# Expert passes over 96 token slots instead of 128 in a mixture-of-experts layer

## The diff under test

`SLOTS = 96` replaces 128 as the number of slots of a pass. Stationary operands, transposes, copies, gather and store are cut to 96 columns or rows; `EXTRA`, the most further passes that can be needed, goes from 3 to 5; and the tables for further passes count two levels (over 96 and over 192 tokens) instead of one.

```diff
+SLOTS = 96
-    EXTRA = (2 * T) // (P + 1)
+    EXTRA = (2 * T) // (SLOTS + 1)
...
-                pool.indirect_dma_start(xg[:], None, h_rows[:, :], bass.IndirectOffsetOnAxis(rows_at[:, 0:1], 0)).then_inc(xg_ready, 16)
+                pool.indirect_dma_start(xg[0:SLOTS, :], None, h_rows[:, :], bass.IndirectOffsetOnAxis(rows_at[0:SLOTS, 0:1], 0)).then_inc(xg_ready, 16)
...
-                            act.activation(eT_hi[:, 0:w, :], YB[:, 3, 0:P * w].rearrange("p (f t) -> p f t", f=w), ACT.Copy).then_inc(eT_hi_ready, 1)
+                            act.activation(eT_hi[:, 0:w, 0:SLOTS], YB[:, 3, 0:SLOTS * w].rearrange("p (f t) -> p f t", f=w), ACT.Copy).then_inc(eT_hi_ready, 1)
...
-            step(dve.tensor_scalar(over[:, 0, :], WB[2][:, 0:NE], float(P), None, ALU.is_gt))
+            for level in range(2):
+                ins = dve.tensor_scalar(over[:, level, :], WB[2][:, 0:NE], float(SLOTS * (level + 1)), None, ALU.is_gt)
+            step(ins)
...
-                    step(dve.tensor_tensor_scan(rank[:, 0, :], ones[:, 0:NE], over[:, 0, :], 0.0, ALU.mult, ALU.add))
-                    step(dve.tensor_tensor(pick, rank[:, 0:1, :].broadcast_to(shape3), number[:], ALU.is_equal))
-                    step(dve.tensor_tensor(pick, pick, over[:, 0:1, :].broadcast_to(shape3), ALU.mult))
+                    step(dve.tensor_tensor_scan(flat(11, 1), ones[:, 0:2 * NE], flat(10, 1), 0.0, ALU.mult, ALU.add))
+                    step(dve.tensor_tensor(either, flat(11, 1).unsqueeze(1).broadcast_to(shape4), number[:], ALU.is_equal))
+                    step(dve.tensor_tensor(either, either, flat(10, 1).unsqueeze(1).broadcast_to(shape4), ALU.mult))
+                    step(dve.tensor_reduce(beyond, either[:, :, NE:], AX, ALU.add))
+                    step(dve.tensor_tensor(pick, pick, either[:, :, NE:], ALU.add))
...
-                            pe.matmul(bank, xs_hi[:, k0 + k, :], hi[:, k, :], start=start, stop=False)
+                            pe.matmul(bank, xs_hi[:, k0 + k, 0:SLOTS], hi[:, k, :], start=start, stop=False)
...
-                                    ins = pe.matmul(YB[:, half, :], a[:, f, :], w[:, k, HALF * half:HALF * (half + 1)],
+                                    ins = pe.matmul(YB[0:SLOTS, half, :], a[:, f, 0:SLOTS], w[:, k, HALF * half:HALF * (half + 1)],
...
-                            ins = pe.transpose(YB[:, 3, P * f:P * (f + 1)], eact[:, P * f:P * (f + 1)], ident[:])
+                            ins = pe.transpose(YB[:, 3, SLOTS * f:SLOTS * (f + 1)], eact[0:SLOTS, P * f:P * (f + 1)], ident[0:SLOTS, 0:SLOTS])
...
-                                ins = pe.transpose(WB[2 * g][:, P * k:P * (k + 1)], xg[:, P * (4 * g + k):P * (4 * g + k + 1)], ident[:])
+                                ins = pe.transpose(WB[2 * g][:, SLOTS * k:SLOTS * (k + 1)], xg[0:SLOTS, P * (4 * g + k):P * (4 * g + k + 1)], ident[0:SLOTS, 0:SLOTS])
```

More of the change, by code:

```diff
@@ L157, in trunk @@
         meta = sb("meta", [P, 1 + EXTRA + 1], I32)
-        number = sb("number", [P, EXTRA, NE])
         idle = sb("idle", [P, 64])
@@ L227, in trunk @@
         eT_lo = se("eT_lo", [P, 4, P], F32R)
-        sel = se("sel", [P, TT, P], F32R)
+        sel = se("sel", [P, TT, SLOTS], F32R)
         selT = se("selT", [P, T], F32R)
@@ L236, in trunk @@
         started = se("started", [P, 3])
-        rout = se("rout", [P, 24, TT, NE])
+        rout = se("rout", [P, 18 + 2 * EXTRA, TT, NE])
         before = se("before", [P, P])
@@ L241, in trunk @@
         picked_r = se("picked_r", [P, 4])
+        number = se("number", [P, EXTRA, 2 * NE])
         s4.close()
@@ L512, in _ @@
             pool.memset(gate_of[:, ITEMS, :], 0.0).then_inc(consts_ready, 1)
-            for k in range(EXTRA):
-                pool.memset(number[:, k, :], float(k + 1)).then_inc(consts_ready, 1)
             for l in range(L):
@@ L559, in _ @@
                               allow_small_or_imprecise_dtypes=True).then_inc(consts_ready, 1)
+                    for k in range(EXTRA):
+                        pool.memset(number[:, k, :], float(k + 1)).then_inc(consts_ready, 1)
                 pool.wait_ge(normed, TT * (2 * l + 2))
@@ L578, in store_rows @@
                 pool.wait_ge(dest_ready, i + 1)
-                pool.indirect_dma_start(y_rows[:, :], bass.IndirectOffsetOnAxis(dest_at[:, i % 2:i % 2 + 1], 0), h[:, i % 2, :], None).then_inc(y_stored, 16)
+                pool.indirect_dma_start(y_rows[:, :], bass.IndirectOffsetOnAxis(dest_at[0:SLOTS, i % 2:i % 2 + 1], 0), h[0:SLOTS, i % 2, :], None).then_inc(y_stored, 16)
             def load_rows(t):
@@ L935, in _ @@
                 act.wait_ge(gathered, g + 1)
-                act.activation(xs_hi[:, 4 * g:4 * g + 4, :], YB[:, 2 + g, :].rearrange("p (k j) -> p k j", k=4), ACT.Copy).then_inc(
+                act.activation(xs_hi[:, 4 * g:4 * g + 4, 0:SLOTS], YB[:, 2 + g, 0:4 * SLOTS].rearrange("p (k j) -> p k j", k=4), ACT.Copy).then_inc(
                     [xs_half_ready, xs_hi_ready][g], 1)
@@ L940, in xs_half @@
                 act.wait_ge(xg_turned, count)
-                act.activation(xs_hi[:, 4 * g:4 * g + 4, :], WB[2 * g].rearrange("p (k j) -> p k j", k=4), ACT.Copy).then_inc(
+                act.activation(xs_hi[:, 4 * g:4 * g + 4, 0:SLOTS], WB[2 * g][:, 0:4 * SLOTS].rearrange("p (k j) -> p k j", k=4), ACT.Copy).then_inc(
                     [xs_half_ready, xs_hi_ready][g], 1)
             def y_part():
-                act.activation(y_hi, YB[:, 0:2, :].rearrange("p a c -> p (a c)"), ACT.Copy, scale=slot_gate[:]).then_inc(y_hi_ready, 1)
+                act.activation(y_hi[0:SLOTS], YB[0:SLOTS, 0:2, :].rearrange("p a c -> p (a c)"), ACT.Copy, scale=slot_gate[0:SLOTS]).then_inc(y_hi_ready, 1)
             def expert(i, prev, stored=True):
@@ L958, in expert @@
                                 act.wait_ge(y_stored, 16 * (prev - 1))
-                            act.activation(h[:, prev % 2, :], YB[:, 0:2, :].rearrange("p a c -> p (a c)"), ACT.Copy,
-                                           scale=slot_gate[:]).then_inc(y_hi_ready, 1)
+                            act.activation(h[0:SLOTS, prev % 2, :], YB[0:SLOTS, 0:2, :].rearrange("p a c -> p (a c)"), ACT.Copy,
+                                           scale=slot_gate[0:SLOTS]).then_inc(y_hi_ready, 1)
                         else:
@@ L976, in expert @@
                             w = 512 if c < EC - 1 else 256
-                            act.activation(eg[:, 0:w], WB[c % 2][:, 0:w], ACT.Silu).then_inc(egate_ready, 1)
+                            act.activation(eg[0:SLOTS, 0:w], WB[c % 2][0:SLOTS, 0:w], ACT.Silu).then_inc(egate_ready, 1)
             def next_two(i):
@@ L999, in _ @@
                     act.wait_ge(y_half_done, last + 1)
-                act.activation(y_hi[:, HALF * half:HALF * (half + 1)], YB[:, half, :], ACT.Copy, scale=slot_gate[:]).then_inc(end_hi, 1)
+                act.activation(y_hi[0:SLOTS, HALF * half:HALF * (half + 1)], YB[0:SLOTS, half, :], ACT.Copy, scale=slot_gate[0:SLOTS]).then_inc(end_hi, 1)
             preload(ACT.Sqrt)
@@ L1547, in _ @@
             dve.tensor_tensor(lead[:, :, 0], lead[:, :, 5], rstd[:], ALU.mult).then_inc(lead_ready, 1)
-            dve.wait_ge(consts_ready, 6 + EXTRA)
+            dve.wait_ge(consts_ready, 6)
             dve.wait_ge(choice_ready, 1)
@@ L1553, in _ @@
             for t in range(TT):
-                ins = dve.tensor_scalar(sel[:, t, :], slot_no[:], place[:, t, 0:1], None, ALU.is_equal)
+                ins = dve.tensor_scalar(sel[:, t, :], slot_no[:, 0:SLOTS], place[:, t, 0:1], None, ALU.is_equal)
             ins.then_inc(sel_ready, 1)
@@ L1580, in select @@
                 for t in range(TT):
-                    ins = dve.tensor_scalar(sel[:, t, :], slot_no[:], cur[:, t:t + 1], None, ALU.is_equal)
+                    ins = dve.tensor_scalar(sel[:, t, :], slot_no[:, 0:SLOTS], cur[:, t:t + 1], None, ALU.is_equal)
                 ins.then_inc(sel_ready, 1)
             def take_picked(bank):
-                dve.tensor_copy(picked_r[:], bank[:, 0:4]).then_inc(picked_ready, 1)
+                dve.tensor_copy(picked_r[0:SLOTS], bank[0:SLOTS, 0:4]).then_inc(picked_ready, 1)
             def turn_rows(i, stored):
@@ L1596, in turn_rows @@
                         dve.wait_ge(y_stored, 16 * (i - 1))
-                    dve.tensor_copy(dest_at[:, i % 2:i % 2 + 1], got[:, 2:3]).then_inc(dest_ready, 1)
+                    dve.tensor_copy(dest_at[0:SLOTS, i % 2:i % 2 + 1], got[0:SLOTS, 2:3]).then_inc(dest_ready, 1)
                 else:
                     dve.wait_ge(y_hi_ready, i)
-                    dve.tensor_scalar(selT[:], token_row[:], got[:, 0:1], None, ALU.is_equal)
+                    dve.tensor_scalar(selT[0:SLOTS], token_row[0:SLOTS], got[0:SLOTS, 0:1], None, ALU.is_equal)
                 if got is picked:
-                    dve.tensor_copy(slot_gate[:], got[:, 1:2]).then_inc(selT_ready, 1)
```

(85 more changed lines are left out.)

## The program it belongs to

```python
def moe_swiglu(h, w_router, we_gate, we_up, we_down):
    hf = h.reshape(B * T, D)                       # 256 x 1024
    logits = (hf @ w_router).astype(jnp.float32)   # 8 experts
    top_v, top_i = lax.top_k(logits, TOP_K)        # TOP_K = 2
    gates = jax.nn.softmax(top_v, axis=-1)
    comb = jnp.sum(jax.nn.one_hot(top_i, N_EXPERTS) * gates[..., None], axis=1)
    y = jnp.zeros_like(hf)
    for e in range(N_EXPERTS):
        y = y + comb[:, e:e + 1] * swiglu(hf, we_gate[e], we_up[e], we_down[e])
    return y
def swiglu(h, wg, wu, wd):                         # wg, wu: 1024 x 2816, wd: 2816 x 1024
    return (jax.nn.silu(h @ wg) * (h @ wu)) @ wd
```

## Where the time went without the edit

| what | value |
|---|---|
| time, median of 3 runs | 1192.56 us (1192.36 to 1192.6) |
| span of the profiled execution | 1190.8 us |
| PE (TensorE matmul) busy | 1178.0 us, 99% |
| PEld (weight load) busy | 992.2 us, 83% |
| DVE (VectorE) busy | 990.2 us, 83% |
| ACT (ScalarE) busy | 784.0 us, 66% |
| chain that ended last | PE 98%, DVE 1% |
| mean granted TensorE clock | 0.998 |

### Profiler output for the unedited kernel

One profiled execution on the slowest core, in us unless ns is written; L12 is line 12 of the kernel. 1 busy time (PEld: TensorE's weight loads), 2 busy tenths in 40 slices (PEclk: granted clock), 3 DMA queues, 4 the chain that ended last, 5 costly groups with the idle time before them and its releaser, 6 DMA issues.

```text
span 1190.8 us, 15679 instructions
## 1 busy us (share of the span) xinstructions
PE 1178.0 (99%) x6216; PEld 992.2 (83%) x6216; DVE 990.2 (83%) x915; ACT 784.0 (66%) x693; POOL 94.2 (8%) x160
## 2 busy tenths in 40 slices
PE   9999999999999999999999999999999999999996
PEld 8987888888898788888888888888888888888885
DVE  5988767556668898899799889879879889979997
ACT  6766544434655667677677677768658668667764
POOL 8230000000123000000000000000000000000000
PEclk9999999999999999999999999999999999999999
DMA  9972665656556279999999999999999999999990
GB/s 283 353 228 71 205 202 179 196 191 181 206 183 209 73 266 369 388 373 379 390 373 394 377 370 395 377 380 388 379 376 391 383 384 378 381 386 377 396 338 38
DMA packets 184999, 362.72 MB, mean 305 GB/s; under 512 B 10568, under 2 KB 70746, under 8 KB 184922
## 3 DMA queue, kind: packets, MB, share of 16 engines
q1 hardware_dynamic: 178170, 343.22, 80.4%
q0 software_dynamic: 6736, 18.43, 4.4%
q10 hardware_dynamic: 16, 0.00, 0.0%
HBM read 350.64 MB, written 7.86 MB: 301 GB/s over the span
## 4 chain that ended last, share of the span: by engine, by line
PE 98%; DVE 1%; DMA 0%; ACT 0%; issue 0%; DVEq 0%; ACTq 0%
PE YB L2294 18%; PE WBS L2273 14%; PE WBS L2275 13%; PE WBS L2274 13%; PE YB L1882 6%; PE WBS L1788 6%; PE WBS L1791 3%; PE YB L1863 3%; PE WBS L1998 2%; PE YB L2285 2%; PE YB L2309 2%; PE WBS L1778 2%; PE WBS L1779 1%; PE WBS L1780 1%; PE YB L2061 1%; PE WBS L1843 1%
## 5 line engine op out<-in xcount | busy, mean ns | idle before, releaser
L1020 DVE TENSOR_TENSOR w_lo<-raw,w_hi 128x2048 fp32r<-128x2048 f32 x319 | 716.9, 2286 | 78.3 <-ACT w_hi L617 77.3
L617 ACT ACTIVATE w_hi<-raw 128x2048 fp32r<-128x2048 f32 x324 | 597.8, 1915 | 6.7 <-DMA raw<-in_w_in 6.6
L2273 PE MATMUL WBS<-w_hi,t_both 128*128 128x512 f32 x704 | 278.0, 395 | 0.0
L2275 PE MATMUL WBS<-w_hi,t_both 128*128 128x512 f32 x704 | 274.7, 390 | 0.0
L2274 PE MATMUL WBS<-w_lo,t_both 128*128 128x512 f32 x704 | 274.2, 389 | 0.0
L2275 PEld LDWEIGHTS WBS<-w_hi,t_both 128*128 128x128 f32 x704 | 132.2, 188 | 28.2
L2274 PEld LDWEIGHTS WBS<-w_lo,t_both 128*128 128x128 f32 x704 | 132.3, 188 | 26.5
L2273 PEld LDWEIGHTS WBS<-w_hi,t_both 128*128 128x128 f32 x704 | 132.2, 188 | 26.2
L971 ACT ACTIVATE eT_hi<-YB 128x512 fp32r<-128x512 f32 (+1 forms) x48 | 27.1, 564 | 143.6 <-PE YB L2309 143.6
L2294 PE MATMUL YB<-w_hi,eT_hi 128*128 128x512 f32 x320 | 99.3, 391 | 0.0
L2294 PE MATMUL YB<-w_lo,eT_hi 128*128 128x512 f32 x320 | 98.7, 390 | 0.0
(11 more groups left out here) (330 smaller groups left out, 1459.2 us busy)
## 6 DMA issues: line engine op xcount, KB each, us to landing
raw<-in_we_down SPq DMA_DIRECT2D x88, 1024.0 KB, 7.1
raw<-in_we_gate SPq DMA_DIRECT2D x80, 1024.0 KB, 6.9
raw<-in_we_up SPq DMA_DIRECT2D x80, 1024.0 KB, 6.9
raw<-in_w_in SPq DMA_DIRECT2D x19, 1024.0 KB, 5.6
raw<-in_wd_gate SPq DMA_DIRECT2D x11, 1024.0 KB, 5.3
raw<-in_wd_up SPq DMA_DIRECT2D x11, 1024.0 KB, 5.5
raw<-in_wd_down SPq DMA_DIRECT2D x11, 1024.0 KB, 5.0
raw<-in_w_out SPq DMA_DIRECT2D x8, 1024.0 KB, 13.2
```

What stands on the lines that cost most here:

```text
L617: act.activation(w_hi[:, hi_slot(n, item), :], raw[slot][:], ACT.Copy).then_inc(hi_ready, 1)
L1020: dve.tensor_tensor(w_lo[:, slot], raw[slot][:], w_hi[:, hi_slot(n, item), :].bitcast(F32), ALU.subtract).then_inc(lo_ready, 1)
L2273: pe.matmul(bank, xs_hi[:, k0 + k, :], hi[:, k, :], start=start, stop=False)
L2275: ins = pe.matmul(bank, xs_lo[:, k0 + k, :], hi[:, k, :], start=False, stop=stop)
```

## Timing with the edit

New time over old: 1.0042, so close to no change.

The changed kernel took 1197.55 us (median of 4 runs, 1197.48 to 1197.81) against 1192.58 us before, a ratio of 1.0042 with a 95% interval of 1.003 to 1.0055: it is slower by 5.0 us, where 3.6 us less were forecast. There was no ninth pass: the gate and up matmuls of a line still come to 704.

What follows compares the result with a forecast made beforehand. The prediction took the expert passes to be bound by TensorE streaming weights; shorter transposes (2.4 to 6 us saved) less some tenths for larger tables gave about 3.5 us less, 1189.0 us, range 1185.0 to 1193.5 us.

Steps and rivals of the forecast that it cites:

- ninth pass: Expert passes: if some expert has 97 to 128 tokens, one more pass costs some 93 us, ending near 1285 us; 4 in 100.
- a narrower stationary operand doesn't change the step: Expert matmuls, 33 x 12 in each of eight passes: cutting the stationary operand from 128 to 96 columns leaves their cost unchanged.
- the transposes: TensorE's path, 240 transposes in all: the identity narrowed to 96 columns saves 0.01 to 0.025 us each, 2.4 to 6 us.
- the rest: Shorter copies and gather move work TensorE isn't waiting for; larger routing tables cost at most some tenths of a microsecond.
- the larger tables: Routing in the first pass: about half a dozen tiny added VectorE operations, at most some tenths of a microsecond of TensorE's time.

## Afterwards

### Why the prediction was wrong

The kernel became 5.0 us slower because most of TensorE's 3168 expert matmuls take a longer step, which costs more than the shorter transposes give back. It has two causes, width and place, and each was undone on the chip.

**The failed step: "a narrower stationary operand doesn't change the step".** It was read from matmuls with 256 moving columns, whose chain shows 0.12 us at 32 and at 128 stationary columns. That is another shape: by their starts in the trace, in ns, these steps are about 117 at 32 columns and 120 at 128, so finer rows of it would not have shown a longer step either. With 512 moving columns the step in an undisturbed stretch is 0.2267 us at 128 stationary columns and 0.230 us at 96 and, for gate and up, at 64. Over 3168 matmuls that would be 10 us. In the changed kernel with its tiles moved back to their old places (1194.07 us), putting the gate and up matmuls back at 128 columns gave 3.4 us (to 1190.68 us); putting the down matmuls back as well shortened the expert passes from 746.5 to 742.7 us, 3.8 us. Together the width costs 7.2 us, and is the main cause. It is less than 10 us, in part because the matmul behind four 96-wide transposes takes 0.23 us at 96 columns and 0.26 at 128. What in TensorE makes the step longer stays open. It isn't the time of the weight load: that falls from 188 to 161 and 134 ns, always below the step. The Trainium skill ("TensorE: Matmul & The Clock Gate", section "LDWEIGHTS (loading the stationary operand)") puts a load at its columns / 1.2 ns; the trace agrees with the slope, 27 ns for 32 columns, but not with the size, as 128 columns took 188 ns and not 107. In the Trainium skill's section "Back-to-back issue gap" of the same page an isolated step at the full clock is the moving columns / 2.4 + 2.5 ns, about 216 ns for 512; here the step was 227 to 233 ns, and it depended on the width and the place of the stationary operand too.

**The step that was missing: addresses.** The prediction counted instructions and their shapes, and not what the diff does to the allocation. It moved all tiles of the later stages by 32 bytes. The step of 512 moving columns was short where stationary and moving operand lay a multiple of 256 bytes apart, and long at the four other distances tried; moved, the down matmuls took 0.2333 us. That reached the dense layer, which the diff doesn't touch (5.47 to 5.60 us for 24 matmuls). Moving the tiles of the changed kernel back gave 3.5 us (1197.55 to 1194.07 us), and moving those of the kernel before by 32 bytes cost 7.6 us (to 1200.2 us). The two prices do not simply add up on a matmul: moved, the down step was 0.233 us at 96 columns and at 128 alike, and in one of the four places of a pass the moved, 96-column down matmuls still ran at 5.44 us for 24. Why, no run here shows.

**Right: the transposes.** They were forecast to save 2.4 to 6 us, from two 96x96 transposes elsewhere, which were quicker but had a longer matmul behind. In the changed kernel they went from 0.44 to 0.33 us for four, and the matmul behind stayed at 0.23: 240 x 0.0275 = 6.6 us, just above that range. With all expert matmuls at 128 columns and the old places, where only the narrower transposes, copies and transfers are left of the change, the matmul behind took 0.26 us, the same 0.03 us more that the forecast had counted. There the steps of all 240, added up from start to start in the trace, came to 17.2 us, against 22.2 in the kernel before: 5.0 us less, within the range. The passes took 742.7 us instead of 748.4, 5.7 us less.

**Right: the rest.** Less work for VectorE, ScalarE and the transfers gained nothing that could be seen, no ninth pass came, and the larger tables left no wait on TensorE's chain.

The terms in one line: -5.7 (transposes and the rest) + 3.8 (down at 96) + 3.4 (gate and up at 96) + 3.5 (places) = 5.0 us, as measured. Each is the difference of two neighbouring runs, so that they add up is little proof by itself; it shows that no further loss lies outside the passes.

### What to carry to other kernels

Where TensorE streams without a wait, as here, fewer stationary columns saved nothing: they cost up to 1.5% of a step. So a pass with fewer rows should narrow what streams (the moving operand of transposes) and leave the stationary operand at 128 columns; for this kernel, with the old places, that would come to about 1187 us, an estimate from a run of 1190.23 us that lost 3.3 us to a wait of its own. A difference of a few nanoseconds a step must be read over many steps (24 matmuls in 5.44 us), in the very shape in question. After a change of buffer sizes compare the addresses: if unchanged code is slower in the new trace, pad the allocation back before anything else is blamed.

### What the runs showed of the hardware that was not expected

- A matmul of 512 moving columns in this float32r stream steps at 226.7 ns with 128 stationary columns (5.44 us for 24) and at 230.0 ns with 96 or 64 (3.45 us for 15 with either), while the weight load gets shorter (188, 161 and 134 ns).
- With 128 columns and the stationary tile 32, 64 or 128 bytes out of step with the moving one, the same matmuls step at about 233 ns (5.59 us for 24), worth 7.6 to 8.2 us of this kernel; at 256 bytes, or with both operands moved by 128, the loss is gone (1192.57 and 1192.59 us).
- A wait of 1.60 us in a busy TensorE was followed by a granted clock of 0.85, 0.50 and 0.80 in the next three stretches of 2 us (1.00 throughout where the wait was absent), and the work behind began 3.3 us late. A level of 0.50 is 1.2 instead of 2.4 GHz.
